# A transformer layer: router and first output weights loaded in the merge, first projection tile over both column halves, modulation sums behind it

### Which function is being tuned?

```python
def adaln(cvec, w_mod, b_mod):
    return jnp.split(jax.nn.silu(cvec) @ w_mod + b_mod, 6, axis=-1)

# merge_branches, last lines
    y = jax.nn.sigmoid(z[..., GA_OFF:GB_OFF]) * y_a + jax.nn.sigmoid(z[..., GB_OFF:IN_COLS]) * y_b
    return y @ w_out

# trunk_layer
    new_hx = hx + g1x * merge_branches(...)
    vx = modulate(rms_norm(new_hx, norm2_g), sh2x, sc2x)
    new_hx = new_hx + g2x * expert_choice_moe(vx, w_router, w_e_gate, w_e_up, w_e_down)

# expert_choice_moe
    probs = jax.nn.softmax((u @ w_router).astype(jnp.float32), axis=-1)
    vals, idx = lax.top_k(jnp.swapaxes(probs, 1, 2), cap)
```

### What was edited?

- The merge's landing tiles (two tiles and the tile of the probabilities) and the router's weights now live through both phases. When the last input tail of the merge is made, ScalarE issues loads of the first three chunks of `w_out` into the landing tiles, and of the router's weights. The projection loads chunks 3 to 7; chunk 3 has a slot of its own, and chunk k from 4 on waits for the tail of chunk k - 4.
- In the merge, VectorE weighs the modulation columns ahead of the gating of a block and not behind its sum; the loads of `w_mod` are issued ahead of the gates'.
- In the projection, TensorE takes both column halves of the first tile for each chunk of `w_out` as it comes, and makes the modulation sums after that tile. VectorE takes the first gate row after the first sums and the rest after the last. The wait for the router's weights moves to the first logits.

```diff
@@ phase_merge: queue of SyncE
+            load_modulation(0, 0)
             load_gates(0)
-            load_modulation(0, 0)
 
             def ahead(j, i, last=False):
 
                 if not last:
                     load_block(2 * j + i + 1, 1 - i)
+                load_modulation(j, i)
                 load_gates(2 * j + i)
-                load_modulation(j, i)
@@ phase_merge: ScalarE, after the heads of the inputs
+            act.wait_ge(v_in, KA)
+            for k in range(STAGES):
+                act.dma_start(landing[k][:], w_out[:, k, :]).then_inc(s_wout[k], 16)
+            act.dma_start(router["w"][:], dram["w_router"].rearrange("a (k p) e -> p (a k) e", p=P)).then_inc(router["landed"], 16)
@@ phase_merge: VectorE
                     m = 2 * j + i
+                    weigh(j, i)
                     v.wait_ge(pe_m.sem, pe_m.after(m, "a"))
...
-                    weigh(j, i)
@@ phase_project: storage and loads
-        w_raw = sb("w_raw", [P, STAGES, D])
+        w_raw = [t[:] for t in landing] + [sb("w_raw", [P, D])[:]]
...
-            sp.dma_start(w_router[:], dram["w_router"].rearrange("a (k p) e -> p (a k) e", p=P)).then_inc(s_router, 16)
-            for k in range(KT):
+            for k in range(PREFETCHED, KT):
                 if k >= STAGES:
                     sp.wait_ge(v_w, k - STAGES + 1)
-                sp.dma_start(w_raw[:, k % STAGES, :], w_out[:, k, :]).then_inc(s_w[k % STAGES], 16)
-                if k < 2:
-                    sp.dma_start(x_tile[k][:], x_flat[k * P:(k + 1) * P, :]).then_inc(s_x[k], 16)
+                sp.dma_start(w_raw[k % STAGES], w_out[:, k, :]).then_inc(s_w[k % STAGES], 16)
+                if k - PREFETCHED < 2:
+                    i = k - PREFETCHED
+                    sp.dma_start(x_tile[i][:], x_flat[i * P:(i + 1) * P, :]).then_inc(s_x[i], 16)
@@ phase_project: TensorE
-            pe.wait_ge(s_router, 16)
-            pe.wait_ge(v_mod, 1)
-            for g in range(2):
-                for half in range(2):
-                    cols = slice(half * N512, (half + 1) * N512)
-                    dst = ps_o[1][:, cols] if g == 0 else ps_v[:, half * KT // 2:(half + 1) * KT // 2, :]
-                    pe.matmul(dst, ones[:], gates[:, g, cols], start=True, stop=True)
-            for m in range(2 * KT):
-                last = pe.matmul(ps_l[:, m:m + 1], weighed[:, m // KT, m % KT * P:(m % KT + 1) * P], ones[:, 0:1], start=True, stop=True)
-            last.then_inc(pe_mod, 1)
-
             pe.sem_inc(pe_turn.sem, pe_turn.credit)
+
+            def sum_modulation():
+
+                pe.wait_ge(v_mod, 1)
+                for g in range(2):
+                    for half in range(2):
+                        cols = slice(half * N512, (half + 1) * N512)
+                        dst = ps_o[1][:, cols] if g == 0 else ps_v[:, half * KT // 2:(half + 1) * KT // 2, :]
+                        last = pe.matmul(dst, ones[:], gates[:, g, cols], start=True, stop=True)
+                    last.then_inc(pe_mod, 1)
+                for m in range(2 * KT):
+                    last = pe.matmul(ps_l[:, m:m + 1], weighed[:, m // KT, m % KT * P:(m % KT + 1) * P], ones[:, 0:1], start=True, stop=True)
+                last.then_inc(pe_mod, 1)
+
+            def first_tile():
+
+                pe.wait_ge(v_split.sem, v_split.after(0, "tail"))
+                for k in range(KT):
+                    pe.wait_ge(v_w, k + 1)
+                    for h in range(2):
+                        cols = slice(h * N512, (h + 1) * N512)
+                        last = matmul3(pe, ps_o[0][:, cols], (y_head[0][:, k, :], y_tail[0][:, k, :]),
+                                       (w_head[:, k, cols], w_tail[:, k, cols]), k == 0, k == KT - 1)
+                        if k == KT - 1:
+                            last.then_inc(pe_main.sem, 1)
+                sum_modulation()
...
             def logits(i):
+                if isinstance(i, int) and i == 0:
+                    pe.wait_ge(s_router, 16)
...
             def body(i, slot):
+                if isinstance(i, int) and i == 0:
+                    first_tile()
+                    return
@@ phase_project: VectorE
             v.wait_ge(pe_mod, 1)
             v.tensor_copy(gates[:, 0, :], ps_o[1][:]).then_inc(v_mod, 1)
+            v.wait_ge(pe_mod, 3)
             v.tensor_copy(gates[:, 1, :], ps_v[:].rearrange("p k t -> p (k t)")).then_inc(v_mod, 1)
```

More of the change, by code:

```diff
@@ L58 @@
 NFILL = 5
+WOUT_SLOTS = 4
 R_BMOD, R_N1, R_N2, R_PS, R_HG, R_LB = 0, 48, 56, 64, 68, 69
@@ L1133, in _, with phase_merge @@
             head(NH - 1, None)
-def phase_merge(nc, dram, keep, y, weighed, spare):
+def phase_merge(nc, dram, keep, y, weighed, landing, router, s_wout):
     KB = len(WINDOWS)
@@ L1156, in sem @@
             return ctx.enter_context(nc.semaphore("m_" + name))
-        landing = [sb(f"landing{i}", [P, T]) for i in range(STAGES - 1)] + [spare]
         in_head = sb("in_head", [P, KA, T], F32R)
@@ L1185, in phase_merge @@
         w_b = dram["w_b"].rearrange("a (k p) n -> p (a k) n", p=P)
+        w_out = dram["w_out"].rearrange("a (k p) n -> p (a k) n", p=P)
         mod_columns = dram["w_mod"].rearrange("a (p k) n -> (a p) k n", k=KT)
@@ L1349, in choose, with phase_project @@
             v.match_replace(left[r % 2][:], best[:, eight], src, -1.0).then_inc(sem, 1)
-def phase_project(nc, dram, keep, y, weighed, probs_t, early):
-    STAGES = 4
+def phase_project(nc, dram, keep, y, weighed, landing, router, s_wout, early):
+    STAGES = WOUT_SLOTS
+    PREFETCHED = len(landing)
+    probs_t = landing[2]
     EARLY_ROUNDS = {6: (0, 5), 7: (5, 9), 8: (9, 12), 9: (12, 14), 10: (14, ROUNDS)}
@@ L1370, in sem @@
             return ctx.enter_context(nc.semaphore("o_" + name))
-        w_raw = sb("w_raw", [P, STAGES, D])
+        w_raw = [t[:] for t in landing] + [sb("w_raw", [P, D])[:]]
         w_head = sb("w_head", [P, KT, D], F32R)
         w_tail = sb("w_tail", [P, KT, D], F32R)
-        w_router = sb("w_router", [P, KT, NE])
+        w_router = router["w"]
         y_head = [sb(f"y_head{i}", [P, KT, P], F32R) for i in range(2)]
@@ L1398, in phase_project @@
         ps_p = psum("probs", [P, N512])
-        s_w = [sem(f"w_landed{i}") for i in range(STAGES)]
-        s_router = sem("router_landed")
+        s_w, s_router = s_wout, router["landed"]
         s_x = [sem(f"x_landed{i}") for i in range(2)]
@@ L1495, in half @@
                 for k in range(KT):
-                    if isinstance(i, int) and i == 0:
-                        pe.wait_ge(v_w, k + 1)
                     last = matmul3(pe, ps_o[slot][:, cols], (y_head[slot][:, k, :], y_tail[slot][:, k, :]),
@@ L1584, in _ @@
                 act.wait_ge(s_w[k % STAGES], 16 * (k // STAGES + 1))
-                act.activation(w_head[:, k, :], w_raw[:, k % STAGES, :], ACT.Copy).then_inc(act_w, 1)
+                act.activation(w_head[:, k, :], w_raw[k % STAGES], ACT.Copy).then_inc(act_w, 1)
             iterations(act, body)
@@ L1644, in _ @@
                 v.wait_ge(act_w, k + 1)
-                v.tensor_tensor(w_tail[:, k, :], w_raw[:, k % STAGES, :], w_head[:, k, :].bitcast(F32), ALU.subtract).then_inc(v_w, 1)
+                v.tensor_tensor(w_tail[:, k, :], w_raw[k % STAGES], w_head[:, k, :].bitcast(F32), ALU.subtract).then_inc(v_w, 1)
             v.wait_ge(pe_mod, 1)
             v.tensor_copy(gates[:, 0, :], ps_o[1][:]).then_inc(v_mod, 1)
+            v.wait_ge(pe_mod, 3)
             v.tensor_copy(gates[:, 1, :], ps_v[:].rearrange("p k t -> p (k t)")).then_inc(v_mod, 1)
@@ L2182, in build @@
             weighed = sb(merge, "weighed", [P, 2, D])
-            phase_merge(nc, dram, keep, y, weighed, probs_t)
-            phase_project(nc, dram, keep, y, weighed, probs_t, early)
+            landing = [sb(merge, f"landing{i}", [P, D]) for i in range(2)] + [probs_t]
+            router = {"w": sb(merge, "w_router", [P, KT, NE]), "landed": merge.enter_context(nc.semaphore("router_landed"))}
+            s_wout = [merge.enter_context(nc.semaphore(f"w_out_landed{i}")) for i in range(WOUT_SLOTS)]
+            phase_merge(nc, dram, keep, y, weighed, landing, router, s_wout)
+            phase_project(nc, dram, keep, y, weighed, landing, router, s_wout, early)
         phase_experts(nc, dram, keep, probs_t, early)
```

### What did one profiled run look like?

How to read it: one execution, slowest core, us unless ns; L and a number is a source line. 1 busy time by engine, 2 the same in 40 slices (tenths; PEclk the granted TensorE clock), 3 DMA queues, 4 the chain that set the end, 5 groups by cost and what they waited for, 6 DMA issues and landing times. The chain is left out here.

```text
span 2090.5 us, 27749 instructions
## 1 busy us (share of the span) xinstructions
PE 1825.1 (87%) x10323; PEld 1501.9 (72%) x10323; DVE 1293.0 (62%) x1397; ACT 758.9 (36%) x924; POOL 650.3 (31%) x386
## 2 busy tenths in 40 slices
PE   6689979999999999999986996970799999999992
PEld 1568857788787878788874885860687878787872
DVE  1490004564746465564635875368599999999983
ACT  2300011231322223231322002542477686777762
POOL 0333334241514324251513430005023324242423
PEclk9799989999999999999997998985899999999996
DMA  6222131010101101010107773314599999999985
GB/s 264 86 70 91 71 100 41 26 41 20 45 15 45 39 21 50 25 43 17 56 32 259 242 231 132 121 71 170 225 367 389 377 392 374 393 374 392 382 320 191
DMA packets 172925, 344.97 MB, mean 165 GB/s; under 512 B 9064, under 2 KB 99917, under 8 KB 172751
## 3 DMA queue, kind: packets, MB, share of 16 engines
q1 hardware_dynamic: 161214, 304.51, 39.9%
q0 software_dynamic: 4608, 16.78, 3.2%
q10 hardware_dynamic: 7056, 23.07, 2.9%
HBM read 308.68 MB, written 35.65 MB: 165 GB/s over the span
## 5 line engine op out<-in xcount | busy, mean ns | idle before, releaser
L84 PE MATMUL h_ps_z<-ux_head,h_w_head 128*128 128x512 f32 (+1 forms) x912 | 345.0, 378 | 28.1 <-POOL h_w_tail L701 28.1
L86 PE MATMUL h_ps_z<-ux_head,h_w_tail 128*128 128x512 f32 (+1 forms) x912 | 336.7, 369 | 0.0
L85 PE MATMUL h_ps_z<-ux_tail,h_w_head 128*128 128x512 f32 (+1 forms) x912 | 336.2, 369 | 0.0
L2009 DVE TENSOR_TENSOR e_w_tail<-e_w_raw,e_w_head 128x2048 fp32r<-128x2048 f32 x122 | 272.5, 2285 | 9.3 <-ACT e_w_head L1922 9.3
L1922 ACT ACTIVATE e_w_head<-e_w_raw 128x2048 fp32r<-128x2048 f32 x128 | 236.3, 1906 | 22.3 <-DMA e_w_raw<-in_w_e_gate 14.1
L84 PEld LDWEIGHTS h_ps_z<-ux_head,h_w_head 128*128 128x128 f32 x912 | 172.9, 190 | 59.6 <-issue 17.6
L699 POOL TENSOR_TENSOR h_w_head<-h_w_raw,h_zeros 128x512 fp32r<-128x512 f32 x90 | 110.0, 1223 | 335.7 <-PE h_ps_z L86 332.3
L1831 POOL TENSOR_TENSOR e_settled<-e_zero_u 128x1 uint32<-128x1 uint32 x16 | 124.1, 7757 | 233.9 <-DVE e_rows L2048 233.9
L86 PEld LDWEIGHTS h_ps_z<-ux_head,h_w_tail 128*128 128x128 f32 x912 | 172.8, 189 | 29.3
L85 PEld LDWEIGHTS h_ps_z<-ux_tail,h_w_head 128*128 128x128 f32 x912 | 173.1, 190 | 26.4
L701 POOL TENSOR_TENSOR h_w_tail<-h_w_raw,h_w_head 128x512 fp32r<-128x512 f32 x90 | 161.3, 1792 | 7.0
(11 more groups left out here) (276 smaller groups left out, 3785.9 us busy)
## 6 DMA issues: line engine op xcount, KB each, us to landing
e_w_raw<-in_w_e_gate SPq DMA_DIRECT2D x64, 1024.0 KB, 9.6
e_w_raw<-in_w_e_up SPq DMA_DIRECT2D x64, 1024.0 KB, 7.2
e_w_raw<-in_w_e_down SPq DMA_DIRECT2D x64, 1024.0 KB, 6.6
h_w_raw<-in_w_in SPq DMA_DIRECT2D x90, 256.0 KB, 2.9
m_w_mod<-in_w_mod SPq DMA_DIRECT2D x16, 1024.0 KB, 5.5
wmod<-in_w_mod SPq DMA_DIRECT2D x4, 2048.0 KB, 16.3
m_gate<-scr_gates SPq DMA_DIRECT2D x16, 512.0 KB, 4.3
b_w_raw<-in_w_in SPq DMA_DIRECT2D x15, 512.0 KB, 3.9
```

The source lines that it names most:

```text
L84: pe.matmul(out, w[0], x[0], start=start, stop=False)
L85: pe.matmul(out, w[0], x[1], start=False, stop=False)
L86: return pe.matmul(out, w[1], x[0], start=False, stop=stop)
L2009: v.tensor_tensor(w_tail[:, n % SPLIT], w_raw[:, n % RAW], w_head[:, n % SPLIT].bitcast(F32), ALU.subtract).then_inc(v_gu.sem, 1)
```

### How long did it take before?

| | before |
|---|---|
| device time, median of 3 (lowest to highest) | 2087.03 us (2086.99 to 2087.41) |
| the profiled execution's own time | 2092.33 us |
| span of the profile | 2090.5 us |
| TensorE busy (PE) | 1825.1 us (87%) |
| VectorE busy (DVE) | 1293.0 us (62%) |
| ScalarE busy (ACT) | 758.9 us (36%) |
| GpSimd busy (POOL) | 650.3 us (31%) |
| mean granted TensorE clock | 0.945 |

### Did it help?

The edit hardly moved the run time (+0.22%).

The changed kernel took 2091.97 us (median of 18 runs, 2088.93 to 2095.09) against 2087.01 us before (18 runs, 2085.57 to 2089.93): a ratio of 1.0022, 95% interval 1.0015 to 1.0029. It is 5.0 us slower, where 7.0 us faster was forecast. The one before took 2092.33 us, 5.3 us above its kernel's median and above all 18 runs; the one after took 2095.09 us, 3.1 us above its median. They differ by 2.8 us and the medians by 5.0.

What follows compares the result with a forecast made beforehand. The prediction took the kernel as bound by TensorE in the merge, then by VectorE and loads where merge turns into projection. It summed 7.9 + 0.6 - 1.5 = 7.0 us gained, for 2080.0 us, range 2077.5 to 2083.6.

Steps and rivals of the forecast that it cites:

- the merge end 7.9 us earlier: End of the merge: weighing placed ahead of gating puts the last weighing beside the last block's products, 7.9 us gained.
- VectorE needs about 14.3 us of a 16.3 us block: Merge blocks: VectorE's need per block, given as speaking against it being late for every block.
- The forecast's own case for a slower kernel: Merge: VectorE late in all eight blocks by 2 us each, 16 us lost against 8.5 gained, 2094.5 us; slower chance 0.04.
- The first sum was placed at 1154 us: Merge's start: first weighing (9.7 us) precedes the first gating; block 0's sum comes at 1154, before TensorE needs it.
- not at 1156.3: Merge's start: TensorE ends block 1 and needs the sum of block 0 at 1156.3.
- one allowance of 1.5 us: Loss allowed for full DMA engines with 1.6 MB more at the merge's start and slower TensorE after the 2.8 us wait.
- the forecast had 27.2 us: Projection, stage's start to tile 1: 27.2 us against 27.8 before, so only 0.6 us gained.
- 17 was said: Projection: end of tile 0 estimated at 17 us after the stage's start, with chunk 7 still waiting for a slot.
- the sums took 7.1 us for 7.4: Projection: sums after tile 0 were put at 1.9 + 1.9 + 3.6 = 7.4 us at the faster pace.
- tile 1 waited 2.8 us for VectorE, as said: Projection: tile 1 waits behind the sums for a 1.2 us copy, small operations and the 1.2 us tail split, 2.8 us together.
- -0.6 + 1.5 were forecast: Terms beside the merge's 7.9: 0.6 us gained in the projection, 1.5 us lost as allowance for loads and slower TensorE.

### Why was the prediction wrong?

**The main cause: in the merge VectorE waits out GpSimd's operations, and the new order moved the weighing onto them.** VectorE weighs the modulation columns, and the change put this ahead of the gating of each row block. The forecast had the merge end 7.9 us earlier, because the last weighing would run beside TensorE's last block. It ended 1.0 us later by the trace (1265.8 against 1264.8 us). TensorE finished its last product at 1257.7 us, and VectorE finished the last block of y 8.1 us behind it; before, that was 2.6 us. With GpSimd's splits of the merge's weights cut to one column from block 1 on, and all else kept, the changed kernel took 2081.87 us instead of 2091.97, with the last block of y 2.6 us behind TensorE. The same cut in the kernel before left it at 2087.67 us, level with its 2087.01. Not all of those 10.1 us is VectorE's waiting: in the traces some 4.6 us is a wait of TensorE in block 2 (the merge's eight row blocks are 0 to 7) and the slow clock behind it, which the cut shortened too. But with the early loads taken out TensorE had no such wait, and the last block of y was still 8.1 us behind it; counted from the end of TensorE's first block that merge took 124.3 us against 125.0 before, 0.7 us gained of the 7.9.

**The step that failed: "VectorE needs about 14.3 us of a 16.3 us block", and so would keep up with TensorE.** I added up VectorE's durations from the kernel before. They held some 2.6 us of waiting for GpSimd already: eight weighing steps took 5.74 us (4.12 alone), and the sum 2.17 us (1.23 alone). GpSimd makes four splits a block, a head and a tail for each branch; one met the weighing and one the sum, and the other two fell where VectorE waited for TensorE or gated from PSUM. In the new order all four splits of a block meet the weighing or the sum, which work in SBUF alone. A first weighing step of 0.35 us took up to 2.48, one of 0.48 us up to 2.57, and a sum up to 2.93. The gating operations, with one input in PSUM, stayed at 1.21 to 1.23 us in every block of both kernels. VectorE's block became 16.9 us in the steady part (y at 1185.40, 1202.27 and 1219.15 us) against TensorE's 16.3 before, so it never caught up; free of GpSimd a block is 11.6 us, as the last one shows (1252.98 to 1264.57). The same 72 us of the merge (1180 to 1252) hold 69.3 us of VectorE's work after and 59.4 before.

**VectorE, by way of GpSimd, held TensorE up as well.** GpSimd's tail split, 2.4 us alone, took 3.25 us between VectorE's operations, and ended at 1224.33 us, just before TensorE began block 6 at 1224.47. TensorE's blocks went from 16.3 to 16.6 us from block 4 on.

The Trainium skill, SBUF — State Buffer, section "Who interferes with whom", says that VectorE and GpSimd share one pair of ports as an exclusive lock, that a VectorE instruction with two SBUF inputs contends with a GpSimd instruction that reads SBUF, and that the one which comes second is blocked until the other ends. The rows of the sum, which has two SBUF inputs, agree: it began at 1219.15 us, 0.04 us into GpSimd's head split, and ended 1.1 us after that split, about the 1.2 us that it takes alone. The weighing step of 2.48 us, with a single tensor as input, shows the same: it began 0.9 us into the tail split and ended at 1224.49 us, 0.2 us after it. The forecast needed such a reading for every pair of operations that the new order lays side by side, and not the sum of old durations.

**The forecast's own case for a slower kernel was near the truth.** It was that weighing ahead of gating makes VectorE late in every one of the eight blocks, by 2 us each, for 2094.5 us, and it stood against a chance of 0.04 for a slower kernel. VectorE was late in every block, but from waiting on GpSimd and not from the length of its own work, and its blocks were 0.6 us longer than TensorE's in the steady part (16.9 against 16.3), not 2. That the sum of this case, 16 us lost against 8.5 gained, so 7.5 lost, lies near the 5.0 measured is in part luck: the wait at the merge's start and the slow clock behind the sums were not in it.

**The start of the merge.** The first sum was placed at 1154 us, and it came at 1154.5. But TensorE was ready for block 2 at 1153.4 and not at 1156.3, and weights that landed late for block 2, and their splits, held it until 1156.85: a wait of 3.4 us, and behind it block 2 took 1.7 us longer than the others, with a granted clock of 0.50 from 1158 to 1160. The forecast didn't name this; it had one allowance of 1.5 us for the loads and the clock. The wait needs both the early loads and the new order: with the weighing put back and the early loads kept it was 0.5 us, and with the early loads taken out and the order kept TensorE had none. It also differs between executions, as it was 1.8 us in a kernel with the same merge. With the early loads taken out the merge was 5.1 us shorter in its trace and the projection up to tile 1 5.0 us longer; the kernel took 2094.09 us. So the early loads are worth 2.1 us by the medians, with intervals that overlap.

**The projection up to tile 1 came out as computed, but not the clock behind it.** From the stage's start to tile 1 the forecast had 27.2 us and the trace 27.3 (27.9 before); tile 0 ended after 17.4 us where 17 was said, the sums took 7.1 us for 7.4, and tile 1 waited 2.8 us for VectorE, as said. But tile 1 then ran 4.0 us at a granted clock of 0.50: 9 products took 4.0 us which take 2.0 at the full clock (72 in 16.3 us in the merge). The forecast had put a slower TensorE there into its 1.5 us as well. From the end of the merge to the gating of tile 1 the changed kernel needs 40.5 us against 39.0. With VectorE's split of y for tile 1 moved ahead of the sums the kernel took 2087.46 us, 4.5 us less and level with before.

**The sum.** Merge +1.5 us (counted from TensorE's first product) and projection up to the gating of tile 1 +1.5 us make +3.0 us in the traces, where -7.9 and -0.6 + 1.5 were forecast. The trace before flatters the change: TensorE's first block of the merge took 30.1 us in it, and 27.2 to 27.7 us in the changed kernel and in three variants that keep the splits, one of them with the weighing where it was. The change doesn't shorten this block where the splits are cut in both kernels (25.2 us before, 26.2 us with the change), so I put the 30.1 us down to that one execution, which is argued and not shown; why it was slow is open. From the end of the first block the merge took 128.9 us against 125.0. These 3.9 us and the projection's 1.5 make 5.4, near the 5.0 of the medians. The 3.9 us are made up so: the weighing behind the last y gone, -7.9; the last y 8.1 and not 2.6 us behind TensorE, +5.5; TensorE's wait in block 2 with the slow clock behind it, +5.3; and its blocks of 16.6 us, +1.0. With the order of the weighing put back, and all else of the change kept, the kernel took 2090.02 us, a ratio to before of 1.0017 (1.0008 to 1.0026) against 1.0022 (1.0015 to 1.0029): the order gains none of its 7.9 us, and whether it costs anything by itself is not shown.

### What carries over to other kernels?

A duration in a profile includes whom the operation ran beside. Before work of VectorE is moved within a loop, look at what GpSimd does at its old place and at its new one, and price every VectorE operation with its inputs in SBUF at the end of the GpSimd operation that it may meet; here that turned an engine with 2 us to spare in each block into the one that sets the time. Before moving short sums behind a tile, look at what they delay: the split that the next tile needs stood behind them, and lifting it out was worth 4.5 us. And before two traces are compared stage by stage, hold each against its kernel's other runs: the one before lay 5.3 us above its median, and that hid a part of the loss.

### What did the runs show of the hardware?

- A VectorE operation with a single SBUF tensor as input and a scalar (`TENSOR_SCALAR`, 128x256 f32) was stretched from 0.35 to 2.48 us beside a GpSimd operation, as much as those with two. GpSimd is held up as well: its tail split of 128x1024 took 2.4 us alone and 3.25 us beside the stretched sum and step.
- TensorE's clock fell behind 32 one-column products (3.6 us) even where the next products followed without a wait: they ran at a granted clock of half from 1287.9 to 1291.0 us in the kernel with the y split moved ahead, and at full clock again after that.
